# A decoder block on eight cores: the weight residuals that GpSimd made in the MLP move to VectorE

## The diff under test

All 64 residuals of the MLP are made by VectorE, in the order of the units; GpSimd keeps the squares. The waits for residuals count on one semaphore.

```diff
-POOL_LO = tuple(_n for _n in range(U_FC1, U_FC2) if (_n - U_FC1) % KT in (5, 7))
@@ def low_made(engine, n):
-        if n in POOL_LO:
-            engine.wait_ge(unit_lo_p, POOL_LO.index(n) + 1)
-        else:
-            engine.wait_ge(unit_lo, n + 1 - U_OUT - sum(m < n for m in POOL_LO))
+        engine.wait_ge(unit_lo, n + 1 - U_OUT)
@@ GpSimd
-        def split_lo(n):
-            pool.wait_ge(unit_hi, n + 1 - U_OUT)
-            pool.tensor_tensor(w_lo[SPLIT_OF[n]][:, :], landed(pool, ("unit", n))[:, :], full(w_hi[SPLIT_OF[n]][:, :]), ALU.subtract) \
-                .then_inc(unit_lo_p, 1)
...
         for j in range(D_FF // D_MODEL):
-            for n in POOL_LO[2 * j:2 * j + 2]:
-                split_lo(n)
             pool.wait_ge(relu_s, j + 1)
             for half in range(2):
                 h = hid[j % 2][:, half * CH:(half + 1) * CH]
                 pool.tensor_tensor(h, h, h, ALU.mult).then_inc(hid_made, 1)
@@ VectorE
         def split_lo(n):
-            if n < UNITS and n not in POOL_LO:
+            if n < UNITS:
                 dve.wait_ge(unit_hi, n + 1 - U_OUT)
                 dve.tensor_tensor(w_lo[SPLIT_OF[n]][:, :], landed(dve, ("unit", n))[:, :], full(w_hi[SPLIT_OF[n]][:, :]), ALU.subtract) \
                     .then_inc(unit_lo, 1)
```

## The computation

```python
D_MODEL, SEQ, D_FF = 1024, 1024, 4096
h = rms_norm(x, g_pre_mlp[l]) * (1.0 + sc2) + sh2
y = jnp.square(jax.nn.relu(h @ w_fc1[l])) @ w_fc2[l]
x = x + gt2 * rms_norm(y, g_post_mlp[l])
```

## The kernel as it stood

| | before |
|---|---|
| time, median of 3 runs (lowest to highest) | 394.12 us (394.09 to 395.1) |
| the profiled execution: its own time | 397.05 us |
| its span on the slowest core (core 4); all cores | 395.1 us; 387.4 to 395.1 us |
| TensorE (PE) busy | 323.6 us, 82% |
| VectorE (DVE) busy | 301.5 us, 76% |
| ScalarE (ACT) busy | 190.3 us, 48% |
| GpSimd (POOL) busy | 77.8 us, 20% |
| `w_lo` on VectorE, 128x1024 | 64 of them, mean 1437 ns |
| `w_lo` on GpSimd, 128x1024 | 8 of them, mean 2937 ns |
| `w_hi` on ScalarE, 128x1024 | 72 of them, mean 1059 ns |
| mean granted TensorE clock, by core | 0.926 to 0.958 |

### One profiled run, no edit

How to read it: one execution, slowest core, us unless ns; L and a number is a source line. 1 busy time by engine, 2 the same in 40 slices (tenths; PEclk the granted TensorE clock), 3 DMA queues, 4 the chain that set the end, 5 groups by cost and what they waited for, 6 DMA issues and landing times.

```text
span 395.1 us, 4642 instructions; the slowest of 8 cores (387.4 to 395.1 us)
## 1 busy us (share of the span) xinstructions
PE 323.6 (82%) x1582; PEld 244.1 (62%) x1582; DVE 301.5 (76%) x486; ACT 190.3 (48%) x301; POOL 77.8 (20%) x77
## 2 busy tenths in 40 slices
PE   0379679679977997999999978872497999899992
PEld 0257457457966884467776754451376777787881
DVE  1687879645997348789898986698559888898882
ACT  2534440012326146277584742354467388786761
POOL 2242422100030005700000100001056286510000
PEclk9998889959995998999999999999589699999998
DMA  6999723991029849999930468999999999999501
GB/s 173 305 297 318 252 62 112 296 328 60 2 60 331 275 165 262 318 337 317 333 136 0 118 238 257 292 310 322 297 263 367 277 313 343 272 319 330 206 0 53
DMA packets 31990, 92.01 MB, mean 233 GB/s; under 512 B 2972, under 2 KB 7772, under 8 KB 31840
## 3 DMA queue, kind: packets, MB, share of 16 engines
q1 hardware_dynamic: 31440, 90.14, 71.8%
q0 software_dynamic: 528, 1.59, 1.3%
HBM read 91.19 MB, written 0.52 MB: 232 GB/s over the span
## 4 chain that ended last, share of the span: by engine, by line
PE 30%; DVE 25%; issue 21%; ACT 9%; DMA 9%; POOL 4%; SPq 1%; POOLq 0%; DVEq 0%; ACTq 0%
PE ps L1282 6%; DVE ssq L822 5%; DMA raw<-in_w_fc 4%; DVE junk L798 4%; PE ps L1134 4%; PE ps L1135 3%; PE ps L1136 3%; ACT h_hi L536 2%; DMA xt<-in_x_t 2%; POOL w_lo L452 2%; PE ps L1248 2%; PE ps L1260 2%; DMA ada<-in_w_ada_t 2%; DVE junk L773 2%; PE ps L1245 2%
## 5 line engine op out<-in xcount | busy, mean ns | idle before, releaser
L763 DVE TENSOR_TENSOR w_lo<-raw,w_hi 128x1024 fp32r<-128x1024 f32 x64 | 90.7, 1437 | 15.3 <-ACT w_hi L522 13.1
L522 ACT ACTIVATE w_hi<-raw 128x1024 fp32r<-128x1024 f32 x72 | 75.9, 1059 | 37.1 <-PE ps L1136 29.8
L1134 PE MATMUL ps<-kv_hi,h_hi 128*128 128x512 f32 (+2 forms) x104 | 39.7, 382 | 25.6 <-POOL kv_lo L443 25.6
L1134 PEld LDWEIGHTS ps<-kv_hi,h_hi 128*128 128x128 f32 x104 | 21.1, 203 | 31.3 <-issue 28.3
L773 DVE SCALAR_TENSOR_TENSOR junk<-raw,silu 128x1024 bf16<-128x1024 f32 x32 | 39.6, 1239 | 0.6
L1135 PE MATMUL ps<-kv_lo,h_hi 128*128 128x512 f32 (+2 forms) x104 | 38.9, 374 | 0.0
L1136 PE MATMUL ps<-kv_hi,h_lo 128*128 128x512 f32 (+2 forms) x104 | 38.9, 374 | 0.0
L1282 PE MATMUL ps<-raw,h_own 128*128 128x512 f32 x64 | 32.2, 628 | 2.1 <-ACT ut L611 1.8
L1134 PE MATMUL ps<-w_hi,h_hi 128*128 128x512 f32 x64 | 28.2, 441 | 6.8 <-DVE w_lo L763 2.7
L1135 PE MATMUL ps<-w_lo,h_hi 128*128 128x512 f32 x64 | 27.1, 424 | 0.0
L1136 PE MATMUL ps<-w_hi,h_lo 128*128 128x512 f32 x64 | 26.9, 420 | 0.0
(11 more groups left out here) (259 smaller groups left out, 690.5 us busy)
## 6 DMA issues: line engine op xcount, KB each, us to landing
raw<-in_w_fc SPq DMA_DIRECT2D x64, 512.0 KB, 8.5
raw<-in_w_ada_t SPq DMA_DIRECT2D x32, 512.0 KB, 12.7
raw<-in_w_main SPq DMA_DIRECT2D x24, 512.0 KB, 13.9
ada<-in_w_ada_t SPq DMA_DIRECT2D x16, 512.0 KB, 8.7
xt<-in_x_t SPq DMA_DIRECT2D x8, 512.0 KB, 13.6
raw<-in_w_out SPq DMA_DIRECT2D x8, 512.0 KB, 10.7
kv_raw<-in_w_kv SPq DMA_DIRECT2D x8, 396.0 KB, 14.2
raw<-in_w_br_pool SPq DMA_DIRECT2D x4, 512.0 KB, 12.7
```

Of the source, the lines that this page charges most:

```text
L522: act.activation(w_hi[SPLIT_OF[n]][:, :], w[:, :], ACT.Copy).then_inc(unit_hi, 1)
L763: dve.tensor_tensor(w_lo[SPLIT_OF[n]][:, :], landed(dve, ("unit", n))[:, :], full(w_hi[SPLIT_OF[n]][:, :]), ALU.subtract) \
L1134: pe.matmul(dst, wh, mh, start=start, stop=False, skip_group_check=skip)
```

## A guess before measuring

TensorE, stopped by late residuals, sets the first half's pace. Removing 2.7, 1.8 and 2.7 us (7.2 together), less 0.6 for a remaining stop and 1 for squares and slack, leaves 4 to 6: 389.2 us, range 386.8 to 392.4.

## Timing with the edit

Faster: a run takes 1.1% less time than it did.

| | before | after |
|---|---|---|
| median of 4 runs (lowest to highest) | 394.61 us (394.09 to 400.43) | 389.94 us (388.79 to 390.87) |
| ratio of the times, 95% interval | | 0.9885 (0.9844 to 0.9925) |
| the profiled execution: its own time; spans of its cores | 397.05 us; 387.4 to 395.1 us | 390.87 us; 383.2 to 388.8 us |
| VectorE busy | 301.5 us | 300.6 us |
| GpSimd busy | 77.8 us | 57.2 us |

The kernel is 1.2% faster. A launch ends with its slowest core, and which core that is changes from run to run, so the question of where the time went is better put core by core.

The account below looks back on a forecast made before the run.

Parts of the forecast that it names:

- The main cause: MLP's first half: TensorE no longer stops for late residuals, 2.7 us behind VectorE's and 1.8 us behind GpSimd's.
- The interference: MLP's first half: GpSimd's residuals slow VectorE's beside them, two taking 6.67 us together where 2.4 would do.
- VectorE's load hardly grew: Eight more residuals on VectorE add 9.8 us; 4.2 us come back from one pair, more from other slowed ones.
- The rest of the stop: Second group: the gate diagonal still stands before VectorE's second residual, leaving TensorE a stop of 0.6 us.
- the strongest way to the other side: VectorE bounds all four groups, about 13 us each against TensorE's 12; 396 us. Slower by over 0.3%: chance 0.04.
- the clock's term: After the long stop the granted clock was 0.50, costing about 2.7 us more, though not on every core.
- the squares' term: A microsecond more goes to squares beside residuals and to slack in the MLP's second half.

## Looking back

### Why the prediction was right, and which term was mis-sized

**The main cause.** TensorE no longer stops for late residuals in the first half of the MLP. Before, it stood 2.7 us in the second group behind a residual of VectorE, and 1.8 us in all behind GpSimd's own on the core examined, with a granted clock of 0.50 after the long stop on five of eight cores. After, 0.3 us of these waits is left. The second group went from 16.1 to 12.3 us and the fourth from 13.1 to 11.8 us, as means of eight cores. 2.2 us came back in the third group, so that the MLP as a whole went from 102.3 to 98.9 us.

**The interference was named rightly, and it is shown.** The forecast said that GpSimd's residuals not only came late but slowed VectorE's. With all residuals on VectorE and eight more of the same shape made by GpSimd for nobody, from buffers of their own, the long stop was back at 2.8 us, behind two VectorE residuals that took 6.69 us together. Both halves of the cause count: with VectorE's 3 us of gate diagonal moved out of the second group, in the kernel before, the stop on VectorE's residual vanished and four stops of 3.2 us in all, on GpSimd's own residuals, were left. So the long stop needed both: the diagonal ahead of VectorE's residuals and GpSimd's residuals beside them.

The Trainium skill, "SBUF — State Buffer", section "SBUF: two separate sides", says that VectorE with two SBUF inputs and a GpSimd instruction that reads SBUF take a port pair as "an exclusive lock, not a bandwidth split": one waits for the other's whole instruction. The traces agree in the sum: two GpSimd residuals (2.4 us each at best) and two of VectorE (1.2 us each) need 7.2 us one after another, and they ended 7.7 us after the first began and 6.6 us after the diagonal, which ran beside it, had ended. They agree for small work too: VectorE's 128x8 addition took 1.00 us beside a square and 0.16 us with GpSimd idle. The same sentence gives the pair to whichever starts first; there the traces differ: two VectorE residuals that began 1.1 and 2.2 us after a square of the second group ran ahead of it at full speed.

**VectorE's load hardly grew,** as forecast: 301.5 us busy before and 300.6 us after, with eight residuals more, because their mean fell from 1437 to 1271 ns.

**The rest of the stop was forecast as 0.6 us and measured 0.3 us.** The diagonal still stands ahead of the second group's second residual.

**The term that was mis-sized is the squares'.** The forecast put down one microsecond for squares beside residuals and for slack in the second half, and took the squares as what would slow VectorE. It was the other way round. VectorE, late behind the diagonal, left no pause to a square for 3.5 us; the two squares took 6.34 us where later ones took 3.15 us, and TensorE's transposes waited 2.1 us for them. On two of eight cores the granted clock fell after that, and the third group took 16.3 us, not 14.7. Without the squares the MLP took 94.9 us, 4.0 us less than after the change. With the squares kept and the diagonal made in the first group, where VectorE idles, it took 94.8 us (two cores), and the second pair of squares 3.32 us, beside which VectorE paused 0.47 us. So the wait came from VectorE's backlog and not from eight residuals a group as such; the second half had no part in it (45.2 us before and after).

**VectorE did not become the bound,** which was the strongest way to the other side. With all residuals on VectorE and no backlog, three groups in a row took 11.8 us each, below the 13 us that this way would have needed and the 12 us assumed for TensorE.

**How much the hit is worth.** Forecast 389.2 us, measured 389.94 us. The forecast added up one core, and the one on which the clock fell longest. It put 2.7 us down to the clock after the long stop; the second group was 2.3 us longer on that core than on those without a dip, 0.7 to 1.0 us on four others and not at all on three. On that core the MLP went from 104.3 to 99.2 us, which is the 4 to 6 us forecast; as a mean of eight cores it lost 3.3 us. The ratio of the times is worth 4.5 us, with an interval from 3.0 to 6.2 us, so the mean of the MLP lies inside it. That the whole time came within 0.8 us of the forecast is in part luck: the clock's term is too large for most cores and the squares' term too small. In the profiled executions the slowest core was before the change the one with that longest MLP, and after it one of 98.9 us that began its MLP late (282.5 us against a mean of 279.7 us). Whether a launch loses its worst core to the change in every execution was not tested.

### What to carry to other kernels

A second engine that helps can cost more than it carries: before counting its work as free, look at how long the neighbour's instructions of the same form take while it runs (here 3.3 us against 1.2 us). When such work is moved, look for the one-off instruction that builds a backlog in the engine's queue, and for what waits on the other engine's small work beside that backlog: with the residuals moved, making a diagonal of 3 us where the engine idled was worth another 4.1 us of the MLP here, and the change itself 3.3 us. Gains at separate stops don't add where a stop is what gave the engine behind it its pauses (2.7 and 2.5 us alone, 3.3 us together). And a merged row's mean hides who was slowed: eight residuals of 1.36 us on average were six at full speed and two of some 2 us.

### What the runs showed of the hardware that was not expected

VectorE's unbroken row kept a square of GpSimd out until it left a pause. The first square of the second group lasted 4.36 us on the core examined, while VectorE's residuals, each begun before the one ahead had ended, ran at 1.21 us. It ended only after a pause of 0.03 us. Once a VectorE residual had itself been held up, the two engines took turns: residuals of 1.95 and 2.05 us and a square of 2.01 us. In the kernel before, where VectorE's diagonal had been held up by a square, the residuals of both took turns at once, 3.3 to 3.4 us each in place of 2.4 and 1.2. With only the second group's two residuals moved, the first square lasted 3.25 us, also until a pause. What in the engines decides this was not tried.

After stops of the same 2.1 us at the same place, the granted clock fell on two cores of eight (0.76 over 7 us on one) and stayed at 1.00 on the others; after the stop of 2.7 us of the kernel before it fell on five of eight, and not on cores 0, 1 and 7. So the price of a stop differs from core to core: the lower clock added 0.7 to 2.3 us to the group where it fell on five cores and nothing on the other three, and a forecast of it needs all cores' rows and not one core's.
